# Expert loop of a decoder layer: fp32 weights used directly, 96-token blocks on four 32-column tiles

## The edit

It changes the dispatch in its sizes and replaces the expert loop on all engines. The dense part keeps its instructions.

- Blocks hold `BT` = 96 tokens, in three groups of 32. The lists get 55 columns in place of 48.
- There are no hi/lo splits in the loop. Weights, tokens and activations are plain float32 operands of the matmul.
- The array is used as four tiles of 32 columns. Tile q (0 to 2) multiplies token group q with column chunk c of the weights; tile 3 does chunk 3 for token group c. So 12 matmuls with 32 stationary columns take the place of what would be 4 with 96.
- A slot is a row group of 128 by 8 KB (gate/up: 2048 columns of 128 rows; down: two rows of 1024). The ring has 12 slots in place of 6.
- The loop is software pipelined: gate/up of block k+1 stands ahead of down of block k, and the activation of a block lies beside another block's down product.
- The program of PE, DVE, ACT, POOL and SP follows that order; transfers are gated by four semaphores `slot_used`, one for each tile.

```diff
+BT = 96
+NG = BT // 32
...
-M_RAW, M_HI, M_LO = 6, 4, 3
-WPB = 12
+GU_K, DN_K = 8, 4
+WPB = GU_K + DN_K
...
+    slot = [at(f"slot{i}", [SLOT], F32, RAW + i * 8 * KB) for i in range(9)]
+    slot += [at(f"slot{9 + i}", [SLOT], F32, O0 + 8 * (i + 1) * KB) for i in range(3)]
...
+    psG = bank[:, 0:3 * 512]
+    psY = bank[:, 3 * 512:5 * 512]
+    psT = bank[:, 5 * 512:7 * 512]
...
+    def slots_used(eng, before, count):
+
+        for t in range(4):
+            eng.wait_ge(slot_used[t], before + (count + LEAD))
...
+        def gate_up_slot(s, e, kk):
+            src = w_gate_up[0][e].rearrange("a (k p) c -> p (a k) c", p=P)[:, kk:kk + 1, :]
+            sp.dma_start(slot[s][:].rearrange("p (k c) -> p k c", k=1), src).then_inc(slot_in[s], 16)
+
+        def down_slot(s, e, j):
+            src = w_down[0][e].rearrange("a (j p i) c -> p (a j) (i c)", p=P, i=2)[:, j:j + 1, :]
+            sp.dma_start(slot[s][:].rearrange("p (k c) -> p k c", k=1), src).then_inc(slot_in[s], 16)
...
+            for j in range(GU_K):
+                slots_used(sp, k * WPB, GU_K + j + 1 - WPB)
+                gate_up_slot((GU_K + j) % WPB, bass.ds(e, 1), j)
...
+        with pool.Fori(0, nb - 1) as k:
             pool.wait_ge(idy_ready, k + 1)
...
+            pool.wait_ge(y_copied, k + 2)
+            pool.wait_ge(marked, k * 2 + 2)
+            g.tensor_tensor(gmark[:, 1:2], gmark[:, 0:1], gmark[:, 0:1], ALU.add).then_inc(marked, 1)
             scatter()
...
+            pool.wait_ge(idx_ready, k + 4)
+            pool.wait_ge(xgT_full, k + 3)
...
+            gather()
...
+        def y_copy(before, count):
+            slots_used(act_, before, count)
+            s.activation(ysb[0:BT, 0:768], psY[0:BT, 0:768], ACT.Copy)
+            for r in range(NG):
+                ins = s.activation(ysb[32 * r:32 * r + 32, 768:1024], psY[BT:P, 256 * r:256 * r + 256], ACT.Copy)
+            ins.then_inc(y_copied, 1)
...
+        with act_.Fori(0, nb - 1) as k:
+            xT_copy(k + 2)
+            gate_sig(k + 1)
+            y_copy(k * WPB, GU_K + WPB)
+            act_.wait_ge(y_out, k * 16 + 16)
...
+        def swiglu(b, before, count, first=False):
+
+            slots_used(dve, before, count)
+            v.tensor_scalar(glu[:], psG4[:, :, 0], LIMIT, None, ALU.min).then_inc(gmin, 1)
+            v.tensor_scalar(lin[:], psG4[:, :, 1], LIMIT, -LIMIT, ALU.min, ALU.max).then_inc(lin_ready, 1)
...
+            for kk in range(GU_K):
+                s_ = (slot0 + kk) % WPB
+                pe.wait_ge(slot_in[s_], arrived(s_))
+                w = slot[s_][:].rearrange("p (h c f) -> p c h f", h=2, c=4)
+                for c in range(3):
+                    for q in range(4):
+                        lhs = xgT[:, kk, 32 * q:32 * q + 32] if q < 3 else xgT[:, kk, 32 * c:32 * c + 32]
+                        ins = mm(psG[32 * q:32 * q + 32, 512 * c:512 * c + 512], lhs, w[:, c if q < 3 else 3],
+                                 start=False, stop=kk == GU_K - 1)
+                        if c == 2:
+                            ins.then_inc(slot_used[q], 1)
...
+                for i in range(2):
+                    for r in range(3):
+                        for q in range(4):
+                            g0 = 32 * (q if q < 3 else r)
+                            c0 = FF * i + 256 * (r if q < 3 else 3)
+                            ins = mm(psY[32 * q:32 * q + 32, 256 * r:256 * r + 256], aT[:, 2 * j + i, g0:g0 + 32],
...
+        with pe.Fori(0, nb - 1) as k:
+            gate_up(k + 1, GU_K, lambda s_: k * 16 + (16 if s_ >= GU_K else 32))
+            pe.wait_ge(aT_ready, k + 1)
+            x_transposes(k + 2)
+            pe.wait_ge(y_copied, k + 1)
+            down(k, GU_K - DN_K, lambda s_: k * 16 + 32)
+            act_transposes(k + 1)
```

More of the change, by code:

```diff
@@ L166, in build @@
     xg = at("xg", [D], F32, H0)
[L167 to L175, removed]
+    xgT = at("xgT", [KD, BT], F32, H0 + 4 * KB)
+    act = at("act", [3, 256], F32, H0 + 8 * KB)
+    glu = at("glu", [3, 256], F32, H0 + 12 * KB)
+    sig = at("sig", [3, 256], F32, H0 + 16 * KB)
+    aT = at("aT", [KD, BT], F32, H0 + 20 * KB)
+    ysb = at("ysb", [D], F32, H0 + 24 * KB)
+    lin = at("lin", [3, 256], F32, H0 + 28 * KB)
+    slot = [at(f"slot{i}", [SLOT], F32, RAW + i * 8 * KB) for i in range(9)]
+    slot += [at(f"slot{9 + i}", [SLOT], F32, O0 + 8 * (i + 1) * KB) for i in range(3)]
     biasf = at("biasf", [3 * D], F32, U0)
@@ L638, in _ @@
+        pool.wait_ge(idy_ready, nb)
+        pool.wait_ge(y_copied, nb + 1)
+        pool.wait_ge(marked, nb * 2)
+        g.tensor_tensor(gmark[:, 1:2], gmark[:, 0:1], gmark[:, 0:1], ALU.add)
         scatter()
@@ L948, in _, with xT_copy, gate_sig @@
-        y_copies(nb)
-        act_.wait_ge(y_out, nb * 16 + 16)
-        act_.wait_ge(xg_in, nb * 16 + 16)
-        act_.wait_ge(xgT_ready, nb * 2 + 2)
+        nb = act_.value_load(nb_i[0:1, 0:1], min_val=MINB, max_val=MAXB)
+        def xT_copy(b):
+            act_.wait_ge(xgT_full, b + 1)
+            s.activation(xgT[:].rearrange("p (h k) t -> p h (k t)", h=2),
+                         psT.rearrange("p (h c) -> p h c", h=2)[:, :, 0:4 * BT], ACT.Copy).then_inc(xgT_ready, 1)
+        def gate_sig(b):
+            act_.wait_ge(gmin, b + 1)
+            s.activation(sig[:], glu[:], ACT.Sigmoid, scale=ALPHA).then_inc(gsig, 1)
@@ L953, in _ @@
+        y_copy(nb * WPB, 0)
+        act_.wait_ge(y_out, nb * 16)
+        act_.wait_ge(xg_in, nb * 16 + 32)
+        act_.wait_ge(xgT_ready, nb + 1)
+        act_.wait_ge(aT_ready, nb)
         act_.sem_inc(blocks_done, 1)
@@ L1297, in _ @@
         step(v.tensor_scalar(nbe[:], cnt[:], 0.0, None, ALU.is_gt))
-        for i in range(1, NT):
-            step(v.scalar_tensor_tensor(out=nbe[:], in0=cnt[:], scalar=float(P * i), in1=nbe[:], op0=ALU.is_gt, op1=ALU.add))
+        for i in range(1, -(-T // BT)):
+            step(v.scalar_tensor_tensor(out=nbe[:], in0=cnt[:], scalar=float(BT * i), in1=nbe[:], op0=ALU.is_gt, op1=ALU.add))
         step(v.tensor_scalar(nbe[:, 0:1], nbe[:, 0:1], 1.0, None, ALU.max))
@@ new lines, in _ @@
+        x_transposes(0)
+        gate_up(0, 0, lambda s_: 16)
+        x_transposes(1)
+        act_transposes(0)
+        with pe.Fori(0, nb - 1) as k:
[5 more added lines that the diff above has]
+            act_transposes(k + 1)
+        pe.wait_ge(y_copied, nb)
+        down(nb - 1, GU_K, lambda s_: nb * 16)
```

385 lines of the change are left out of this document (141 added, 244 removed).

## The program it belongs to

```python
logits = xt @ w_router + b_router            # 512 tokens, 32 experts
top_val, top_idx = lax.top_k(logits, 4)
gates = jax.nn.softmax(top_val, axis=-1)
# tokens sorted by expert, each expert's tokens padded to whole blocks; for every block:
gu = xb @ w_gate_up[e] + b_gate_up[e]        # (block, 1024) @ (1024, 2048), float32
x_glu, x_lin = jnp.split(gu, 2, axis=-1)
x_glu = jnp.minimum(x_glu, 7.0); x_lin = jnp.clip(x_lin, -7.0, 7.0)
act = x_glu * jax.nn.sigmoid(1.702 * x_glu) * (x_lin + 1.0)
y = act @ w_down[e] + b_down[e]              # (block, 1024) @ (1024, 1024), float32
out = out.at[tok].add(y * gate)
```

## Baseline

| | |
|---|---|
| time, median of 3 runs | 2558.24 us (2558.08 to 2558.94) |
| span of the profiled execution | 2555.1 us |
| PE busy | 2131.7 us, 83% |
| DVE busy | 1672.5 us, 65% |
| ACT busy | 1296.7 us, 51% |
| moved by DMA | 506.52 MB |
| mean granted clock of PE | 0.901 |

### One profiled run, no edit

How to read it: one execution, slowest core, us unless ns; L and a number is a source line. 1 busy time by engine, 2 the same in 40 slices (tenths; PEclk the granted TensorE clock), 3 DMA queues, 4 the chain that set the end, 5 groups by cost and what they waited for, 6 DMA issues and landing times.

```text
span 2555.1 us, 27563 instructions
## 1 busy us (share of the span) xinstructions
PE 2131.7 (83%) x9450; PEld 1695.3 (66%) x9450; DVE 1672.5 (65%) x1633; ACT 1296.7 (51%) x1302; POOL 653.4 (26%) x419
## 2 busy tenths in 40 slices
PE   4987777995698988739898989898989898989892
PEld 3766666784377865627676767676767676767672
DVE  3344444325533333378888888888888888888886
ACT  3333433224422243117676767676767676767671
POOL 3033333000000000214333333333333333333332
PEclk9988888997799989859999999999999999999996
DMA  5311111230043320139888989898989888989884
GB/s 167 114 33 33 33 33 50 95 104 0 1 117 114 132 83 17 29 136 329 299 320 294 325 293 317 296 323 295 316 295 322 291 314 296 321 297 315 297 306 176
DMA packets 294053, 506.52 MB, mean 198 GB/s; under 512 B 39201, under 2 KB 80177, under 8 KB 293777
## 3 DMA queue, kind: packets, MB, share of 16 engines
q1 hardware_dynamic: 274640, 486.60, 55.0%
q0 software_dynamic: 9504, 16.80, 1.9%
q10 hardware_dynamic: 9856, 2.42, 0.5%
HBM read 502.06 MB, written 24.67 MB: 206 GB/s over the span
## 4 chain that ended last, share of the span: by engine, by line
PE 62%; DVE 25%; issue 5%; ACT 5%; POOL 1%; ACTq 1%; DMA 1%; DVEq 0%; POOLq 0%; SPq 0%
PE bank L1432 18%; PE bank L1433 17%; PE bank L1434 17%; DVE wlo L412 11%; DVE act L1375 3%; PE bank L1514 2%; ACT Ss L820 1%; PE bank L1761 1%; PE bank L1638 1%; PE bank L1630 1%; DVE act L1372 1%; PE bank L1791 1%; DVE aT_lo L1383 1%; DVE res L1413 1%; ACTq L651 1%
## 5 line engine op out<-in xcount | busy, mean ns | idle before, releaser
L412 DVE TENSOR_TENSOR wlo<-raw,whi 128x2048 fp32r<-128x2048 f32 x320 | 857.0, 2695 | 77.7 <-ACT whi L926 76.3
L926 ACT ACTIVATE whi<-raw 128x2048 fp32r<-128x2048 f32 x384 | 715.4, 1908 | 35.8 <-PE bank L1434 35.4
L412 POOL TENSOR_TENSOR wlo<-raw,whi 128x2048 fp32r<-128x2048 f32 x64 | 326.2, 5097 | 395.4 <-PE bank L1434 395.4
L1432 PE MATMUL bank<-whi,xgT_hi 128*128 128x512 f32 x1024 | 426.1, 416 | 1.1
L1433 PE MATMUL bank<-wlo,xgT_hi 128*128 128x512 f32 x1024 | 400.5, 391 | 0.0
L1434 PE MATMUL bank<-whi,xgT_lo 128*128 128x512 f32 x1024 | 400.4, 391 | 0.0
L1432 PE MATMUL bank<-whi,aT_hi 128*128 128x512 f32 x512 | 235.4, 460 | 121.6 <-DVE wlo L412 121.6
L978 DVE TENSOR_TENSOR wlo<-raw,whi 128x2048 fp32r<-128x2048 f32 x58 | 134.5, 2320 | 211.4 <-ACT whi L673 211.3
L1432 PEld LDWEIGHTS bank<-whi,xgT_hi 128*128 128x128 f32 x1024 | 194.0, 189 | 55.1 <-POOL wlo L412 14.2
L1433 PE MATMUL bank<-wlo,aT_hi 128*128 128x512 f32 x512 | 225.3, 440 | 0.0
L1434 PE MATMUL bank<-whi,aT_lo 128*128 128x512 f32 x512 | 223.1, 436 | 0.0
(11 more groups left out here) (288 smaller groups left out, 3363.2 us busy)
## 6 DMA issues: line engine op xcount, KB each, us to landing
raw<-in_w_gate_up_dram SPq DMA_DIRECT2D x256, 1024.0 KB, 5.7
raw<-in_w_down_dram SPq DMA_DIRECT2D x128, 1024.0 KB, 7.2
raw<-in_w_in_dram SPq DMA_DIRECT2D x26, 1024.0 KB, 5.2
yg<-y_d SPq DMA_DIRECT2D x16, 512.0 KB, 8.6
raw<-in_w_in_dram SPq DMA_DIRECT2D x16, 256.0 KB, 4.4
raw<-in_w_branch_a_dram SPq DMA_DIRECT2D x4, 1024.0 KB, 5.1
raw<-in_w_branch_b_dram SPq DMA_DIRECT2D x16, 256.0 KB, 7.9
raw<-in_w_mix_out_dram SPq DMA_DIRECT2D x4, 1024.0 KB, 5.3
```

The source lines that it names most:

```text
L412: ops.tensor_tensor(m_lo_at[j % M_LO][:], m_raw_at[j % M_RAW][:], m_hi_at[j % M_HI][:].bitcast(F32), ALU.subtract).then_inc(m_lod_p if j i ...
L926: s.activation(m_hi_at[j % M_HI][:], m_raw_at[j % M_RAW][:], ACT.Copy).then_inc(m_hid, 1)
L1432: mm(out_, l_hi, r_hi, start=first, stop=False)
```

## Expected

Bound before: PE work stretched by a chain of splits. Start 1145.6, 32 blocks of 34.1 (1091.2), first activation 3.6 and tail 43.6 give span 2287, median 2290; with 10 us of friction 2300 us, range 2260 to 2410.

## On the chip

Change in run time: -10.5%.

| | before | after |
|---|---|---|
| median (lowest to highest) | 2558.45 us (2558.08 to 2558.94) | 2289.28 us (2287.75 to 2289.45) |
| ratio, with its 95% interval | | 0.8948 [0.8938, 0.8959] |
| span of the profiled execution | 2555.1 us | 2286.0 us |
| PE busy | 2131.7 us | 1978.2 us |
| DVE busy | 1672.5 us | 688.2 us |

The change saves 269 us, 10.5%. The forecast was 2300 us.

What follows compares the result with a forecast made beforehand.

Steps and rivals of the forecast that it cites:

- PE work stretched by a chain of splits: Old loop: a block's 42.6 us is PE work held up by `wlo` splits, with transfers not far behind.
- I take four for four: Loop products: four column tiles overlap fully, so 123.9 us of products take 31.0 us a block.
- The rival of partial overlap: Loop products: four tiles overlap only in part; slower than before under f = 3.14 (chance 0.10), 2350 to 2530 us (0.04).
- Bias, transposes, switches: PE's other work in a block: bias matmuls 1.0 us, transposes 1.5, four switches between whole array and tiles 0.6.
- the 0.3 of friction: Loop: 0.3 us a block, 10 us in all, added because PE's 34.1 and DMA's 31.3 will not mesh fully.
- The start: Before the loop: dispatch grows 1.6 us, token transposes start at 1142.8 and gate/up of block 0 at 1145.6.
- First activation uncovered: Block 0: the activation chain, about 4.5 us, lacks the down product's cover and costs 3.6 us once.
- DMA: Loop transfers: 411 MB at 411 GB/s take 1000 us, 31.3 a block, under PE's 34.1.
- the rival's own condition: Loop transfers: if 8 KB rows do not pass 354 GB/s, DMA becomes the bound, 2346 us; chance 0.17 for 2330 to 2370.
- Instruction fetch: Loop's branch: if the longer body does not fit, each branch waits 0 to 5 us a block, 2300 to 2460; chance 0.12.
- The clock: Loop: narrow tiles or short pauses lower the clock a tenth of the time, 3.4 us a block, 2410 us; chance 0.03.
- What would show it: Loop signs: PE near full at clock 1.0, transposes 34.1 us apart, DMA near 390 GB/s, no `slot` wait over 1 us.

Runs made afterwards that it cites:

- k_before_two: The kernel before with two matmuls in place of three in the loop (hi by lo left out), splits kept: 2423.6 us, ratio 0.9471.
- e_tile_major: The changed kernel with the same matmuls reordered, all of one tile ahead of the next tile's, in gate/up and down: 3186.7 us, ratio 1.2458.
- f_gather_first: The changed kernel with the loop's first weight loads held back until the first gather has landed: 2283.1 us, ratio 0.8928.
- h_no_cover: The changed kernel with the transposes of `act` put ahead of the down product that covered the activation: 2490.8 us, ratio 0.9738.
- a_less_pe: The changed kernel with a third of the products' matmuls left out and all transfers kept: 2219.1 us, ratio 0.8676.
- b_rows_2kb: The changed kernel with the same bytes loaded in rows of 2 KB in place of 8 KB: 2296.1 us, ratio 0.8975.
- i_down_by_three: The changed kernel with three products (six matmul instructions) of a tile in a row in down only: 2455.7 us, ratio 0.9599.
- j_down_by_two: The changed kernel with two products (four matmul instructions) of a tile in a row in down only: 2289.8 us, ratio 0.8948.
- d_half_bytes: The changed kernel loading half of each row, in 4 KB rows, and multiplying that half twice, PE's work unchanged: 2289.3 us, ratio 0.8949.

## Afterwards

### Why the prediction was right, point by point

- **What bounds the kernel before**: "PE work stretched by a chain of splits". Borne out by k_before_two: of 10.9 us of PE work that it takes out of a block, the kernel gains 4.2, and then DVE is full.
- **Overlap, "I take four for four"**: right, 31.2 us a block of products against 31.0, and the mechanism is the one forecast. This was read from two tiles, and it rested, unsaid, on the order in which the kernel lists its matmuls. By the order of e_tile_major, the same tiles gave a kernel 25% slower than before. The rival of partial overlap named the right danger but not what decides it. The earlier trace rows could not tell: there four matmul instructions of one tile stood ahead of the next one's, the longest stretch that costs nothing in the runs here. Nothing in the prediction's working excluded a longer one, so that the kernel's order has stretches of two is in part luck.
- **Bias, transposes, switches**: 0.98 and 1.62 measured, 1.0 and 1.5 forecast. The 0.6 for switches and the 0.3 of friction are nearly absent. Differences of starts add up to the period of themselves, so a switch's cost would lie inside these terms; but the period of 33.8 is only 0.3 over the forecast's own 31.0 + 1.0 + 1.5, where 0.9 was added. This is the largest wrong term, -0.6 x 32 = -19 us against the 34.4 used.
- **The start**: products' start was forecast at 1145.6 and came at 1150.7, 5.1 us late. The forecast added the longer dispatch and took the gather's time as before; that the first loads, issued 0.6 us ahead of it, would hold it up was missed. f_gather_first shows that the loads are the cause.
- **First activation uncovered**: 4.7 us in place of 3.6, for two reasons. The timeline of block 0 and the groups of the kernel after show them:

```profile
1176.62 1.28 ACT L892 ACT_TABLE_LOAD   x1
1178.86 1.50 DVE L1333 TENSOR_TENSOR act<-lin,sig 128x768 f32<-128x768 f32 x1 [0.75 <-ACT sig L892]
...
L1333 DVE TENSOR_TENSOR act<-lin,sig 128x768 f32<-128x768 f32 x32 | 50.2, 1570 | 3.6 <-ACT sig L892 0.7
```

  ACT loads its function table for the sigmoid, 1.28 us, and DVE waits 0.75 us for the sigmoid behind it; the forecast had no such term. It comes once: in mid-loop of h_no_cover, where the same chain is uncovered without it, the wait is 4.1 us. And the step "four operations of 768 columns, 1.5 x 0.69 = 1.03 each" fails for the multiply that writes `act` in the order of the transposes: 1.50 us here, 1570 ns on average. Its output alternates between two places in a row; that this is the reason was not tried. The other three take 0.96. All of it counts once, as the 31 further activations lie under down.
- **Adding up**: -19 + 5.1 + 1.1 leaves 2287. What is left of the loop, 2242.4 - 1150.7 - 32 x 33.8 - 4.7 = 5.4 us, stood in the forecast as 3.3 of low clock. It holds the last block's 1.5 us wait, which the forecast did not have, and some 4 of low clock, by these windows of the kernel after: one behind the first gate/up's start, one behind the wait for `act`.

```profile
1150.00:1158.00 8.00, 7.28 (x48) 2.17 (x52) 0.15 (x1) 0.57 (x1) 0.96 (x1) 0.60 0.32 115
...
1180.00:1184.00 4.00, 3.59 (x26) 1.92 (x30) 1.51 (x6) 0.00 (x0) 0.00 (x0) 0.57 0.15 51
```
- **The tail**: 43.6 forecast, 43.6 measured. The forecast counted from the last matmul's start and the measurement from its end; counted alike, it is 0.4 us longer than forecast.
- **DMA**: taken at 411 GB/s and 31.3 a block, under PE. a_less_pe gives 405 and 31.6. The Trainium skill, DMA: Bandwidth & Descriptors (section Bandwidth), gives about 358 GB/s as each core's share when both cores of a memory domain stream. Here the other cores were idle and the window says 405. So the prediction's "by the page the loop would be DMA-bound" took a figure for another case. The Trainium skill, HBM Reference (Specifications (TRN2)), says the same: a core that streams alone measures well above its share; the 405 agrees. The premise that rows of 2 KB cap at 354 to 372 fell with b_rows_2kb, by a little: 376. That 8 KB rows stay at 354, the rival's own condition, fell with the 405.
- **Instruction fetch**: fell. The queue moved 40 packets in place of 34, and two of them in 900 us of the loop, by the queues of that window of the kernel after:

```profile
q8 instruction: 2, 0.03, 0.0%
```

  A refetch of the body on each of 27 passes would show 27 at the least.
- **The clock**: 1.00 in mid-loop, so that rival fell too. h_no_cover shows it was a real one: a pause of 4 us in each block lowers it.
- **What would show it**: all its signs were there but one. The DMA share was to tell whether transfers set the time, beside a period over 35 us; the period said no while the share said 1.00, and only the list of waits settled it.

### What to carry to other kernels

Column tiles pay where the stationary operand is narrow, and only if the program alternates between them: of float32, keep at most four matmul instructions (two products) of one tile in a row before the next tile's turn. When PE and DMA both read as full, look at who waits for whom, or take away half the bytes; and keep a bound's runner-up in view (here 31.6 under 33.8), as it says what the next step on PE can bring at most. A short gather on which all depends goes ahead of bulk loads, not 0.6 us behind them: that was worth about 5 us here.

### What the runs showed of the hardware

- With float32 on four column tiles, the next tile starts once no more than four matmul instructions of the tile ahead have not ended, and all four tiles can hold four each. Overlap is 2.7 and 1.4 times with stretches of 6 and 12 (e_tile_major), 2.6 with 6 (i_down_by_three), and full with 4 (j_down_by_two) and 2. The matmuls of different tiles do not start in program order: in e_tile_major the second tile's first starts at 1536.21, the first tile's last at 1536.85.
- Float32 on four column tiles keeps the full fourfold overlap over a whole loop: 123.9 us of products in 31.2.
- A DMA share of 1.00 does not tell whether transfers limit: the changed kernel shows 1.00 at 395 GB/s without a wait of PE for a slot, and a_less_pe 1.01 at 405 with 197 waits in 900 us.
- An indirect gather of 96 rows issued 0.6 us behind four 1 MiB loads takes 9.2 us to its reader; alone it takes 4.4 (f_gather_first). Behind loads of half the bytes it takes 10.5 (d_half_bytes).
- A pause of PE of 4.1 us in each block brings the lower clock behind it: down takes 11.9 us on average in place of 10.5 (h_no_cover).
- ACT's table load takes 1.28 us and comes once in the changed loop.
